# A Fourier mixer's first matmuls moved into the MLP stage ahead of it, and its halves reordered

**Profile.** The page is one execution under the profiler, slowest core; times in us unless marked ns, Lnnn a source line. Parts: engine busy times, 40 slices in busy tenths (PEclk is TensorE's granted clock), DMA queues, the critical chain, the costliest instruction groups (busy, mean ns, idle before and its releaser), DMA issues.

```text
span 2274.0 us, 26564 instructions; the slowest of 8 cores (2251.1 to 2274.0 us)
## 1 busy us (share of the span) xinstructions
PE 1984.6 (87%) x11152; PEld 952.6 (42%) x11152; DVE 1124.7 (49%) x1635; ACT 780.7 (34%) x1185; POOL 175.2 (8%) x218
## 2 busy tenths in 40 slices
PE   1365989999998899999965688999999888999996
PEld 0132444444444444444421244444444444444443
DVE  0478665431265465322477876553124736542246
ACT  1577343320033443310138834333102444332000
POOL 0000130000001210000000004000000031000000
PEclk9777989999999999999977888999999898999996
DMA  9743225554531036455040211455442301333202
GB/s 196 134 80 53 38 38 88 98 109 85 122 93 42 1 58 128 83 103 104 9 83 0 37 20 25 88 96 110 95 92 111 79 1 38 56 56 56 44 25 100
DMA packets 25039, 163.36 MB, mean 72 GB/s; under 512 B 2876, under 2 KB 3412, under 8 KB 8024
## 3 DMA queue, kind: packets, MB, share of 16 engines
q0 software_dynamic: 18432, 131.34, 32.1%
q1 hardware_dynamic: 6488, 30.33, 3.8%
HBM read 286.63 MB, written 6.34 MB: 129 GB/s over the span
## 4 chain that ended last, share of the span: by engine, by line
PE 70%; DVE 13%; issue 8%; DMA 5%; ACT 3%; another core or an unknown queue 0%; POOL 0%; SPq 0%; DVEq 0%; POOLq 0%; ACTq 0%
PE pb L315 68%; DVE XS L333 4%; DVE BIG L348 2%; DMA XS<-xin 2%; ACT BIG L324 1%; DVE BIG L333 1%; DVE BIG L727 1%; DVE XS L348 1%; DMA RING<-ffn_w 1%; PE pb L318 1%; DMA RING<-w_ada 1%; PE pb L321 1%; DVE RING L348 1%; DMA BIG<-w_out_c 1%; DVE XS L339 1%
## 5 line engine op out<-in xcount | busy, mean ns | idle before, releaser
L315 PE MATMUL pb<-BIG,RING 128*128 128x512 bf16 x3840 | 867.8, 384 | 19.9 <-DMA BIG<-HB 17.2
L315 PE MATMUL pb<-HB,RING 128*128 128x512 bf16 x3648 | 839.7, 392 | 39.9 <-ACT HB L324 15.8
L315 PEld LDWEIGHTS pb<-HB,RING 128*128 128x128 bf16 x3648 | 363.3, 101 | 493.0 <-issue 63.0
L315 PEld LDWEIGHTS pb<-BIG,RING 128*128 128x128 bf16 x3840 | 370.5, 99 | 452.1 <-issue 29.2
L348 DVE SCALAR_TENSOR_TENSOR BIG<-pb,BIG 128x512 bf16<-128x512 f32 x384 | 265.2, 691 | 353.6 <-ACT BIG L324 341.0
L348 DVE SCALAR_TENSOR_TENSOR XS<-pb,MOD,XS 128x512 f32<-128x512 f32 x192 | 143.5, 749 | 586.8 <-PE pb L315 586.8
L324 ACT ACTIVATE BIG<-pb 128x512 bf16<-128x512 f32 (+1 forms) x432 | 256.3, 597 | 505.0 <-PE pb L315 458.1
L324 ACT ACTIVATE HB<-XS 128x512 bf16<-128x512 f32 x192 | 121.0, 630 | 738.2 <-DVE XS L348 737.9
L315 PE MATMUL pb<-BIG 128*128 128x512 bf16 (+4 forms) x568 | 130.9, 373 | 123.2 <-ACT BIG L327 101.8
L333 DVE TENSOR_TENSOR XS<-XS,pb 128x1024 f32<-128x1024 f32 x192 | 231.4, 1215 | 13.6 <-PE pb L321 10.2
L324 ACT ACTIVATE HB<-XS,B2T,G2T 128x512 bf16<-128x512 f32 x168 | 127.0, 803 | 41.3 <-DVE XS L333 41.3
(11 more groups left out here) (76 smaller groups left out, 823.1 us busy)
## 6 DMA issues: line engine op xcount, KB each, us to landing
RING<-ffn_w POOLq DMA_DIRECT2D x64, 1024.0 KB, 8.3
RING<-w_ada POOLq DMA_DIRECT2D x48, 1024.0 KB, 12.4
RING<-w_in_ab POOLq DMA_DIRECT2D x8, 1024.0 KB, 9.4
BIG<-pd SPq DMA_DIRECT2D x4, 2048.0 KB, 10.2
BIG<-w_out_c SPq DMA_DIRECT2D x4, 2048.0 KB, 8.8
XS<-xin SPq DMA_DIRECT2D x8, 768.0 KB, 55.0
yout<-XS SPq DMA_DIRECT2D x12, 512.0 KB, 3.3
RING<-w_out_ab POOLq DMA_DIRECT2D x4, 1024.0 KB, 8.0
```

The costliest lines, as they stand in the source:

```text
L315: P.add("pe", lambda e: e.matmul(out, lhsT=lhsT, rhs=rhs, start=start, stop=stop), reads, writes)
```

**Old kernel.**

| what | value |
|---|---|
| profiled execution, its own time | 2275.71 us |
| its span, slowest core (core 1) | 2274.0 us |
| spans of the eight cores | 2251.1 to 2274.0 us |
| TensorE (PE) busy | 1984.6 us, 87% |
| VectorE (DVE) / ScalarE (ACT) busy | 1124.7 us, 49% / 780.7 us, 34% |
| chain that ended last, by engine | PE 70%, DVE 13%, issue 8%, DMA 5%, ACT 3% |
| step1's matmuls (CS), both odd layers | 192, median 273 ns |
| layer 1's mixer, first to last step1 matmul of blocks 0 and 1 | from 674.83 us, step2 from 689.23 us |
| one LayerNorm pass on DVE (128x1024) | 1215 ns mean |
| groups of eight 128x512 matmuls back to back | a new one each 1.73 us |

**Reference program.**

```python
def fourier_mixer(h):
    # real part of the 2-D DFT over (positions, group channels), per channel group
    B_, S = h.shape[:2]
    hg = h.astype(jnp.float32).reshape(B_, S, FNET_GROUPS, FNET_GROUP_DIM)
    f = jnp.fft.fft2(hg, axes=(1, 3), norm='ortho').real
    return f.reshape(B_, S, D_MODEL).astype(h.dtype)
...
for l in range(DEPTH):
    sh1, sc1, g1, sh2, sc2, g2 = ada_mod(cond, w_ada[l], b_ada[l])
    h = x * (1 + sc1) + sh1
    ...
    else:
        mix = fourier_mixer(h) @ w_out_c[j]
    x = layer_norm(DEEPNORM_ALPHA * x + g1 * mix, ln_g[l, 0], ln_b[l, 0])
    h = x * (1 + sc2) + sh2
    f = jnp.square(jax.nn.relu(h @ ffn_w1[l])) @ ffn_w2[l]
    x = layer_norm(DEEPNORM_ALPHA * x + g2 * f, ln_g[l, 1], ln_b[l, 1])
```

**Patch.**

- `step1` for tiles 0 to 3 (block 0's tokens) is placed after the first two w2 groups of the last block (b = 2) of the MLP before an odd mixer, two tiles after each; the mixer itself begins with tiles 4 to 7. Y's first eight tiles, WF, PD2 and FB lie elsewhere in BIG for that.
- `step2`'s eight slices go sine halves first (slices 1, 3, 5, 7, then 0, 2, 4, 6), and the small DMA of the four rows is issued after the last sine slice, not after the last slice.
- Four LayerNorm pieces are driven beside the four remaining `step1` tiles, one each, and two beside each group of `step2`; `step2(0)` leaves its copies to ScalarE alone (before: in turn with VectorE); `fold_w(1)` comes one group later.
- `make_g2b2` moves to the start, and the load of PD2 behind the last LayerNorm piece.

```diff
         elif b == 1:
-            WF = bigf(8192, 4096).rearrange("p (k n) -> p k n", k=8)
+            WF = bigf(12288, 4096).rearrange("p (k n) -> p k n", k=8)
             bWF = fenced_pe("WF")
             oddb[l]["WF"] = (WF, bWF)
+            oddb[l]["Y01"] = bigb(8192, 4096).rearrange("p (s g n) -> p s g n", s=8, g=4)
+            oddb[l]["bY"] = [fenced_pe("Y%d" % s_) for s_ in range(8)]
             DMA("sp", WF.rearrange("p k n -> p (k n)"), w_out_c[j, 0], [], [bWF])
...
+            if both and g0:
+                VCOPY(yv, bk[:], [bb], [bYt])
+            else:
+                ACOPY(yv, bk[:], [bb], [bYt])
...
             if h == 0:
                 DMA("sp", WF.rearrange("p k n -> p (k n)"), w_out_c[j, 1], [], [bWF])
-            else:
-                DMA("sp", PD2.rearrange("p c s n -> p (c s n)"), pd2.rearrange("p c s n -> p (c s n)"), [], [bWF])
...
-                    ko, m, c = i - 1, 128, (i - 1) % 2
+                    ko, m, c = (1, 3, 5, 7, 0, 2, 4, 6)[i - 1], 128, int(i < 5)
...
+                if i == 4:
+                    DMA("sp", FB[0:1, 1::2, blk(b)], EB, [bEB], [bFB[k][b] for k in range(1, KC, 2)])
                 yield
-            DMA("sp", FB[0:1, 1::2, blk(b)], EB, [bEB], [bFB[k][b] for k in range(1, KC, 2)])
-
-        for t in range(8):
-            step1(t, t > 5)
+
+        make_g2b2(0, l, 3, 2 * l)
+        for t in range(4, 8):
+            step1(t, yt(t), bY[t], False)
             drive(background, 1)
-        make_g2b2(0, l, 3, 2 * l)
-        for i, _ in enumerate(step2(0, True)):
-            drive(background, 1)
+        for i, _ in enumerate(step2(0, False)):
+            drive(background, 2)
             if i == 1:
                 fold_w(0)
-            if i == 6:
+            if i == 7:
                 fold_w(1)
-            if i > 4:
-                trickle(1)
+            if i > 5:
+                trickle(2)
         drain_background()
         flush_deferred()
+        DMA("sp", PD2.rearrange("p c s n -> p (c s n)"), pd2.rearrange("p c s n -> p (c s n)"), [], [bWF])
         mark("  oproj%d" % l)
         run_interleaved([step2(1, False), oproj(l, 0, FB, bFB, 2 * l)])
...
             for i, dc in enumerate(range(4, 8)):
                 w2_group(res[i][0], res[i][1], dc, b)
                 drive(background, (3, 5, 5, 0)[i])
+                if not lastl and l % 2 == 0 and b == 2 and i < 2:
+                    for t in (2 * i, 2 * i + 1):
+                        step1(t, oddb[l + 1]["Y01"][:, t], oddb[l + 1]["bY"][t], False)
```

More of the change, by code:

```diff
@@ L865, in odd_pre, with step1 @@
         elif b == 1:
-            WF = bigf(8192, 4096).rearrange("p (k n) -> p k n", k=8)
+            WF = bigf(12288, 4096).rearrange("p (k n) -> p k n", k=8)
             bWF = fenced_pe("WF")
             oddb[l]["WF"] = (WF, bWF)
+            oddb[l]["Y01"] = bigb(8192, 4096).rearrange("p (s g n) -> p s g n", s=8, g=4)
+            oddb[l]["bY"] = [fenced_pe("Y%d" % s_) for s_ in range(8)]
             DMA("sp", WF.rearrange("p k n -> p (k n)"), w_out_c[j, 0], [], [bWF])
+    def step1(t, yv4, bYt, both):
+        b = t // 4
+        for g0 in range(0, 4, 2):
+            bk, bb = next_bank()
+            for g in (g0, g0 + 1):
+                gs = slice((g - g0) * 256, (g - g0 + 1) * 256)
+                for kk in range(2):
+                    MM(bk[:, gs], HB[:, 2 * g + kk, t * 128:(t + 1) * 128], CS[:, kk, :], kk == 0, kk == 1,
+                       [bHB[2 * g + kk][b], bCS], [bb])
+            yv = yv4[:, g0:g0 + 2, :].rearrange("p g n -> p (g n)")
+            if both and g0:
+                VCOPY(yv, bk[:], [bb], [bYt])
+            else:
+                ACOPY(yv, bk[:], [bb], [bYt])
     def odd_mixer(l, j):
@@ L873, in odd_mixer, with yt @@
         WF, bWF = oddb[l]["WF"]
[L874 to L878, removed]
+        PD2 = bigb(12288, 512).rearrange("p (c s n) -> p c s n", c=2, s=2)
+        FB = bigb(16384, 6144).rearrange("p (k t) -> p k t", k=8)
+        Y01, Y2 = oddb[l]["Y01"], bigb(22528, 2048).rearrange("p (s g n) -> p s g n", s=4, g=4)
         bFB = [[fenced_pe("FB%d_%d" % (k, b)) for b in range(NB)] for k in range(KC)]
-        bY = [fenced_pe("Y%d" % s) for s in range(NT)]
+        bY = oddb[l]["bY"] + [fenced_pe("Y%d" % s_) for s_ in range(8, NT)]
+        def yt(t):
+            return Y01[:, t] if t < 8 else Y2[:, t - 8]
         st["slot"] = 0
@@ L922, in step2 @@
                 else:
-                    ko, m, c = i - 1, 128, (i - 1) % 2
+                    ko, m, c = (1, 3, 5, 7, 0, 2, 4, 6)[i - 1], 128, int(i < 5)
                 def ysl(t):
                     if i == 0:
-                        return Y[:, t, :, 128]
-                    return Y[:, t, ko // 2, c * 128:(c + 1) * 128]
+                        return yt(t)[:, :, 128]
+                    return yt(t)[:, ko // 2, c * 128:(c + 1) * 128]
                 if b < 2:
@@ L961, in odd_mixer @@
         for t in range(8, 12):
-            step1(t, False)
+            step1(t, yt(t), bY[t], False)
         run_interleaved([step2(2, False), oproj(l, 1, FB, bFB, 2 * l)])
```

**Estimate beforehand.** TensorE was taken to bound the w2 stage, leaving its mixer waits to gain: 9.8 us at the mixer's start plus about 4 at block 2, twice 13.8 = 27.6 us, taken as 26; forecast 2249 us, range 2238 to 2263.

**Outcome.** The kernel now needs 0.6% less time.

The kernel after takes 2256.43 us in the median of 14 runs against 2271.69 us in the median of 14 runs before; the ratio is 0.994 with a 95% interval of 0.9922 to 0.9959. The ratio leaves out the slow runs, in which the cores of a die show a lower granted clock, and so it isn't quite the quotient of the medians. It stands for 13.6 us (9.3 to 17.7 us), about half of the 26 us that were forecast, at a time inside the forecast range. The profiled execution took 2256.92 us (span 2255.4 us, core 7).

The account below looks back on a forecast made before the run.

Parts of the forecast that it names:

- a sum of 13.8 us for each of two layers: Layers 1 and 3: 9.8 us at the mixer's start plus about 4 us at block 2; 27.6 us in all, taken as 26.
- Tiles put into w2 are only moved: w2 stage, TensorE busy without a gap: 32 step1 matmuls put there cost the 3.5 to 3.8 us they save later.
- Six banks free, so no stall in step2(0): Mixer's start: with copies on ScalarE, no TensorE stall; nine groups of 1.73 us end near 701, against 712.5 before.
- ScalarE's copies queue behind LayerNorm writes: Mixer: these copies wait behind LayerNorm writes that wait for the weight fold; reason to take 26 us, not 27.6.
- The earlier start of step2: Mixer's start: with four step1 tiles gone from there, step2 can start near 685.3 instead of 689.2.
- Block 2's row DMA: Block 2, 6.75 us wait, then seven matmuls in 3.17 us: some 2 us of each go, about 4 us.
- The strongest way to a slower kernel: ScalarE's copies stall step2(0), inserted tiles break w2's run: 12 us lost per layer against 8 gained, 2283 us; slower 0.03.

**Why the prediction was right in direction and too high in size.**

**The outcome and its main cause.** The change gave 13.6 us of 2271.69 (ratio 0.994, 0.9922 to 0.9959), where 26 us were forecast, from a sum of 13.8 us for each of two layers. Two parts earned, and a wait that was not foreseen took about as much as one of them gave. The small row DMA, issued after the sine halves, gave by itself, put into the old kernel, a ratio of 0.9936 (0.9905 to 0.9966): as much as the whole change. LayerNorm driven faster beside step2, with step2's copies on ScalarE, gave some 5 us a layer, but it was eaten by a PSUM bank clash that the moved step1 tiles brought into the MLP stage, and that is the main cause of the missing half: the last w2 group waited 5.09 us, and its 32 matmuls took 8.77 in place of 7.07 us, 6.8 us in layer 1 of the profiled core. With that one group put on another bank and nothing else changed, the way from block 2's first w2 group to the mixer's first output projection fell by 5.9 us a layer, and the ratio to the old kernel was 0.9906 (0.9876 to 0.9935). The intervals of the whole times overlap; the cost of the clash rests on the timelines of one execution of each kernel, eight cores and two layers. Where step2(0) was led past a second held bank as well, in layer 1, the way from block 2's first w2 group to the next MLP took 134.0 us against 145.3 in the old kernel: 11.3 us, near the 13.8 us of the sum.

**Tiles put into w2 are only moved, for 3.5 to 3.8 us: the step that failed.** The work itself was sized rightly: with the clash removed, the stretch from block 2's first w2 group to the end of w2 took 27.1 us with the tiles in it and 23.5 us without them, 3.6 us more. With the clash it took 34.7 us. Each tile also takes two turns of the rotating bank counter, which the prediction did not follow. Eight turns on, the counter gave the last group the bank that the LayerNorm of block 1 had been booked to return and was still reading. The counter's order is the program's; when a bank is really empty is decided by VectorE's queue. The Trainium skill, "Perfetto Trace Analysis", section "Matmuls", says that independent matmul groups should rotate through different banks so that emptying one overlaps the next group's matmuls. The trace agrees only where the next bank is empty: here the groups did rotate, and the group stood 5.09 us.

**Six banks free, so no stall in step2(0): wrong for the same reason.** Six banks were free, and six groups ran (48 matmuls in 10.63 us). The seventh was given the bank that LayerNorm still read and waited 2.20 us, although banks emptied earlier lay unused. Where an experiment led the groups past that bank, 80 matmuls ran in one line of 17.64 us; in the other odd layer of the same run, where the edit hit the held bank, a 2.19 us wait stayed. The forecast that ScalarE's copies queue behind LayerNorm writes was given as a risk; they do queue, but they held no bank that was wanted in layer 1 of that run.

**The earlier start of step2: right, near the size.** It was to come 3.9 us earlier. Counted from the end of the last w2 group it began 6.3 us later in place of 13.2 (means of eight cores and two layers; on the profiled cores 6.25 us, 687.05 to 693.30, and 14.5 us, 674.75 to 689.23). That is 6.9 us, but part of it is the other side of the clash: some waits behind w2 are short only because VectorE and ScalarE had caught up during the 5.09 us. With the clash removed step2 began 8.5 us after w2, 4.7 us earlier than in the old kernel, and the wait for the last statistics rose from 0.35 to 1.13 us. The moved tiles' own 3.6 us are most of that.

**The moved tiles against their place in the mixer.** With the tiles put back and the rest of the change kept, the way from block 2's first w2 group to the first output projection was 58.4 us, as good as with the tiles in w2 and the clash removed (58.1 us), and 5.6 us better than the change as it stands (64.0 us). So the move of the tiles earned hardly anything even without the clash; what earned at the mixer's start was the rest: 58.4 us with it and without the move, against 63.7 us with the row DMA's new place alone. The difference lies inside step2(0), from whose start to the first output projection 19.7 us passed in place of 24.6. The rest is LayerNorm driven two pieces at a time and the copies on ScalarE, with small moves of other work (a weight fold, a table's load); which of them earned was not tried. Nor was the kernel with the tiles put back and step2(0) led past the held bank, where it still waited 1.45 to 2.05 us.

**Block 2's row DMA: right where it was looked for.** About 4 us a layer were forecast, with one last copy left to wait for. The 6.75 us wait became 1.35 and 2.44 us, for ScalarE's last two copies, and the stretch up to the end of the projection's first group fell from 64.7 to 60.0 us. Some 1.7 us came back at once: from there to the next MLP's first matmul the time rose from 15.1 to 16.8 us, so that 3.0 us a layer were left. Within that stretch the profile after has eight matmuls in 3.57 us and a granted clock of 0.53 (777 to 785 us, core 7), where the kernel before has 2.41 us for the same eight on its slowest core.

**The other side.** The strongest way to a slower kernel was a stall in step2(0) through ScalarE's copies, and a broken steady run in w2. It was half right: the inserted tiles did break w2's steady run, and slow matmuls followed, though by way of the bank; the stall in step2(0) came from VectorE's reading. They did not outweigh what the row DMA and the faster LayerNorm gave.

**What to carry to other kernels.**

Work put into a full stage of TensorE can cost more than its matmuls: it takes turns in whatever rotates there, and the groups behind it land on other banks. Here 3.6 us of moved work cost 11.2 us in that stage. Follow the bank counter through the program before counting on a free slot, and compare each bank's release by the last reader's queue, not by the place where the program books it as free. When a change moves several things, time the cheapest alone: here a reordering of nine groups and one DMA gave as much as the whole. On a page, idle time that stays nearly the same while its releaser changes was here the sign that one wait had gone and another had come (19.9 us, mostly ended by a DMA; 18.8 us, mostly by VectorE).

**What the runs showed of the hardware that was not expected.**

A 5.09 us wait cost TensorE more than itself: the 32 matmuls behind it took 8.77 us on the profiled core in place of 7.07, and 8.4 to 10.0 us over all cores and both odd layers, so 1.4 to 3.0 us more. The weight loads behind the wait are 0.43 us apart (679.44, 679.87), with a granted clock of 0.66 over 678 to 683 us, part of it at 1.2 GHz; at 2.4 GHz a group of eight takes 1.73 us, 0.216 us each. The Trainium skill, "TensorE: Matmul & The Clock Gate", section "Wait — 56ns, not 53.3ns?", gives 426.7 and 215.7 ns for 512 columns at the two levels; the trace agrees with both.

A shorter wait did not always cost the same. In the kernel after, the 32 matmuls behind the 2.20 us wait in step2(0) took about 8.8 us in 13 of the 16 layers (eight cores, two odd layers) and 7.18 us in three. With the tiles put back, 48 matmuls ran at full speed (10.63 us) behind waits of 1.45 to 2.05 us in all 16. What decides between them was not tried.
